# Minimum of two neighbouring score banks by one VectorE instruction, in both attentions

## The chip, the cores and the metric

The kernel runs on one core of a Trainium2 chip. The metric is the device time of one execution in microseconds (us). The engines are TensorE (PE; its weight loads are shown as PEld), VectorE (DVE), ScalarE (ACT), GpSimd (POOL) and SyncE (SP, which issues the DMAs). Each runs its own queue in order, and they meet through semaphores. PE writes PSUM, which has banks of 512 fp32 columns on 128 partitions; DVE and ACT read it.

## The reference

It is one inference step of a two-layer backbone over 128 context tokens and 1024 latent tokens, 1024 wide. Layer 0 has differential attention (4 heads with two softmax maps each) beside an mLSTM, layer 1 has grouped-query attention (16 query heads, 4 key heads). What matters here is the softmax attention over blocks of 128 queries:

```
s = jnp.einsum('bqhgcd,bkhcd->bhgcqk', qi.astype(F32), kf)
p = jnp.einsum('bhgcqk,c->bhgqk', jax.nn.softmax(s, axis=-1), mix)
return jnp.einsum('bhgqk,bkhe->bqhge', p, vf).astype(v.dtype)
```

A block of context queries sees 128 keys; a block of latent queries sees 1152 keys (1024 latent ones and 128 cached ones). Softmax needs the largest score of each row before its exponentials.

## The kernel before

The work is written out by stages, each with one queue per engine: modulation, norm, projections, mLSTM, differential attention (`differential_queries`), output projection and feed-forward of layer 0, then the same for layer 1 with `grouped_queries`. Both attentions go over 9 query tiles of 128 tokens, the first of them context, and over four units in each tile: a head (two maps) in the differential one, a key head with its four query heads (four maps) in the grouped one. Latent tiles are 8, so there are 32 latent units in each.

The scores of a map are computed with negated keys, so the row's largest score is the minimum of what is stored. The 1152 keys are taken in three chunks of 384; a chunk is one PSUM bank of `score_banks`, of which there are four, used in turn without regard to where a map begins. A step of the loop works on three units at once: x (scores, minimum, exponentials), v (the unit before: normalised and turned) and w (two before: product with the values).

- PE, in a written order (`step` in each tensor block): `scores(x, n)` (L1182, L1183; L1549, L1550) waits until the exponentials have read the bank's last content (`e_done`); `turn` (L1195, L1567) transposes blocks of probabilities; `product` (L1209, L1210; L1579, L1580) multiplies with the values. A step begins with chunk 1 of x and ends with chunk 0 of the next unit.
- DVE: `maximum(x, m, ...)` reduces each chunk as its scores come (L1326, L1708) into `chunk_minima`, then their three results into `minus_max` (L1333, L1717). `probs_lo` (L1350, L1724) makes the low halves of the turned probabilities, and one of them stands behind the first chunk of some maps: in the differential attention in map 0, in the grouped one in maps 1, 2 and 3 (the argument `between`). `queries_lo` (L1317, L1695) makes the low halves of the queries of the next unit. `mix` (L1342) joins the two maps, `take_output` (L1357; L1731, L1732) reads the product's bank.
- ACT: three exponentials per map (L1269, L1645), each of one bank, all waiting for `minus_max`; and the high halves (`probs_hi`, L1281, L1656; `queries_hi`, L1259, L1637).
- POOL: sums the rows and scales the probabilities.

The order within each engine is fixed by the program; nothing is planned at run time. A map's three chunks lie in banks that start at `(x.bank + 3m) % 4` in the differential attention (0 or 2 for map 0, 3 or 1 for map 1) and `3m % 4` in the grouped one (0, 3, 2, 1 for maps 0 to 3).

Of the kernel before, what the change touches and what calls it, by code (L numbers as in the profile page):

```python
# [22 lines left out]
ALU = mybir.AluOpType  # L23
AX = mybir.AxisListType

P = 128
# [27 lines left out]
for _name, _n in _SIZES:  # L54
    PAR[_name] = (_at, _at + _n)
    _at += _n
N_PAR = _at


class Link:  # L60
# [12 lines left out]
class Program:  # L73
# [936 lines left out]
    def differential_queries(self, src, keys, values):  # L1010
# [4 lines left out]
        nc = self.nc  # L1015
        M = 4
# [3 lines left out]
        s_done, reduced, m_done, e_done = (self.sem("da_" + x) for x in ("scores", "chunk_min", "minus_max", "exps"))  # L1020
# [5 lines left out]
        class Unit:  # L1026
            def __init__(self, t, h, ctx):
                self.t, self.h, self.ctx = t, h, ctx
                self.groups, self.blocks = (1, 1) if ctx else (3, 3)
                self.chunks, self.width = (1, P) if ctx else (3, CW)  # L1030
                self.n = t * M + h
                self.s = self.n * 2 if ctx else (t - 1) * (6 * M) + (2 * M + 6 * h)
                self.bank = (2 * h if ctx else 6 * h) % 4
                self.tr = self.n if ctx else (t - 1) * (3 * M) + (M + 3 * h)
                self.ring = h if ctx else M + 3 * h
                self.slot = h % 2
# [31 lines left out]
        with ExitStack() as s2:  # L1068
# [4 lines left out]
            second_map = self.sb(s2, "second_map", [P, NT * P])  # L1073
            pT_hi = self.sb(s2, "pT_hi", [P, 3, CW], F32R)
            pT_lo = self.sb(s2, "pT_lo", [P, 3, CW], F32R)
            low = self.sb(s2, "chunk_minima", [P, 2, 3])
            nb = self.sb(s2, "minus_max", [P, 2])
            sums = self.sb(s2, "row_sums", [P, 2, 2, 3])
            total = self.sb(s2, "row_total", [P, 2, 2])
# [19 lines left out]
            with nc.Block() as block:  # L1099
# [213 lines left out]
                @block.vector  # L1313
                def _(dve):
                    def queries_lo(x):
                        dve.wait_ge(q_hi, x.n + 1)
                        nc.vector.tensor_tensor(qT_lo[:, x.slot], qbank[:, 0:2], qT_hi[:, x.slot].bitcast(F32), ALU.subtract).then_inc(q_lo, 1)  # L1317

                    def maximum(x, m, v, w):


                        ch = x.chunks
                        for c in range(ch):
                            n = m * ch + c
                            dve.wait_ge(s_done, x.s + (n + 1))
                            nc.vector.tensor_reduce(low[:, m, c:c + 1], sbank[:, (x.bank + n) % 4, 0:x.width], AX.X, ALU.min).then_inc(reduced, 1)  # L1326
                            if m == 0 and c == 0:
                                probs_lo(w, 0)
                        dve.wait_ge(reduced, x.s + (m + 1) * ch)
                        if v is not None:  # L1330

                            dve.wait_ge(e_done, x.s - v.chunks * (1 - m))
                        nc.vector.tensor_reduce(nb[:, m:m + 1], low[:, m, 0:ch], AX.X, ALU.min).then_inc(m_done, 1)  # L1333

                    def mix(v):

                        if v is None:
                            return
                        dve.wait_ge(scaled, v.n + 1)
                        dve.wait_ge(weighted, v.n + 1)  # L1340
                        cols = slice(0, v.chunks * v.width)
                        nc.vector.scalar_tensor_tensor(out=first_map[:, v.slot, cols], in0=second_map[:, cols], scalar=total[:, v.slot, 1:2],  # L1342
                                                       in1=first_map[:, v.slot, cols], op0=ALU.mult, op1=ALU.add).then_inc(mixed, 1)

                    def probs_lo(v, i):
                        if v is None or i >= v.groups:
                            return
                        dve.wait_ge(pt_hi, v.tr + (i + 1))
                        ring, w = (v.ring + i) % 3, v.blocks * P
                        nc.vector.tensor_tensor(pT_lo[:, ring, 0:w], tbank[:, (v.ring + i) % 2, 0:w], pT_hi[:, ring, 0:w].bitcast(F32),  # L1350
                                                ALU.subtract).then_inc(pt_lo, 1)

                    def take_output(w):
                        dve.wait_ge(o_low_part, w.n + 1)
                        if w.h == 0 and not w.ctx:
                            dve.wait_ge(on_turned, w.t)
                        nc.vector.tensor_tensor(on[:, w.h], obank[:, 0:P], low_part[:], ALU.add).then_inc(o_read, 1)  # L1357

                    def mean_squares(t):
                        dve.wait_ge(squared, t + 1)  # L1360
                        nc.vector.tensor_reduce(st[:, 0], on2[:], AX.X, ALU.add).then_inc(o_reduced, 1)
                        dve.wait_ge(o_reduced, t + 1)
                        nc.vector.tensor_scalar(st[:, 1], st[:, 0], 1.0 / P, EPS, ALU.mult, ALU.add).then_inc(averaged, 1)

                    def tile_lo(t):
                        dve.wait_ge(on_hi, t + 1)
                        cols = slice(t * P, (t + 1) * P) if isinstance(t, int) else bass.ds(t * P, P)
                        nc.vector.tensor_tensor(self.lo[:, 0:M, cols], qbank[:], self.hi[:, 0:M, cols].bitcast(F32), ALU.subtract).then_inc(on_lo, 1)

                    def step(x, v, w, nxt):  # L1370
                        if x is not None:
                            maximum(x, 0, v, w)
                        else:
                            probs_lo(w, 0)
                        if turns_tile(w):
                            mean_squares(w.t - 1)
                        probs_lo(w, 1)
                        mix(v)
                        if x is not None:
                            maximum(x, 1, v, w)  # L1380
                        probs_lo(w, 2)
                        if nxt is not None:
                            queries_lo(nxt)
                        if turns_tile(w):
                            tile_lo(w.t - 1)
                        if w is not None:
                            take_output(w)

                    queries_lo(Unit(0, 0, True))
                    over_steps(dve, step)  # L1390
                    mean_squares(NL)
                    tile_lo(NL)


    def grouped_queries(self, src, keys, values):
# [5 lines left out]
        nc = self.nc  # L1401
        M = 4
# [9 lines left out]
        class Unit:  # L1412
            def __init__(self, t, g, ctx):
                self.t, self.g, self.ctx = t, g, ctx
                self.blocks = 1 if ctx else NB
                self.chunks, self.width = (1, P) if ctx else (3, CW)
                self.n = t * M + g
                self.heads = self.n * M
                self.s = self.n * M if ctx else (t - 1) * (3 * M * M) + (M * M + 3 * M * g)
                self.tr = self.n if ctx else (t - 1) * (M * NB) + (M + NB * g)  # L1420
                self.ring = g if ctx else M + NB * g
                self.sums = self.n * M if ctx else (t - 1) * (3 * M * M) + (M * M + 3 * M * g)
                self.slot = g % 2

        def step_units(t, g, kind):
# [29 lines left out]
        with ExitStack() as s2:  # L1455
# [3 lines left out]
            probs = self.sb(s2, "probs", [P, 2, M, NB * P])  # L1459
            pT_hi = self.sb(s2, "pT_hi", [P, 4, M * P], F32R)  # L1460
            pT_lo = self.sb(s2, "pT_lo", [P, 4, M * P], F32R)
            low = self.sb(s2, "chunk_minima", [P, 2, 3])
            nb = self.sb(s2, "minus_max", [P, 2])
            sums = self.sb(s2, "row_sums", [P, 2, M, 3])
            total = self.sb(s2, "row_total", [P, 2, M])
# [10 lines left out]
            with nc.Block() as block:  # L1476
# [214 lines left out]
                def _(dve):  # L1691
# [5 lines left out]
                    def maximum(x, m, v, between=None):  # L1697


                        if x is None:  # L1700
                            if between is not None:
                                between()
                            return
                        i, ch = m % 2, x.chunks
                        for c in range(ch):
                            n = m * ch + c
                            dve.wait_ge(s_done, x.s + (n + 1))
                            nc.vector.tensor_reduce(low[:, i, c:c + 1], sbank[:, n % 4, 0:x.width], AX.X, ALU.min).then_inc(reduced, 1)  # L1708
                            if c == 0 and between is not None:
                                between()  # L1710
                        dve.wait_ge(reduced, x.s + (m + 1) * ch)

                        if m > 0 and not (x.ctx and x.g == 0 and m == 1):
                            dve.wait_ge(e_done, x.s + ch * (m - 1))
                        elif m == 0 and v is not None:
                            dve.wait_ge(e_done, x.s - v.chunks)
                        nc.vector.tensor_reduce(nb[:, i:i + 1], low[:, i, 0:ch], AX.X, ALU.min).then_inc(m_done, 1)  # L1717

                    def probs_lo(v, i):
                        if v is None or i >= v.blocks:  # L1720
# [678 lines left out]
```

## Time and profile before

| what | us |
|---|---|
| median of three runs (3987.31 to 3989.81) | 3988.17 |
| profiled execution, first to last instruction | 3988.1 |
| PE busy | 3424.4 (86%) |
| DVE busy | 1966.0 (49%) |
| POOL busy | 1820.2 (46%) |
| ACT busy | 1161.0 (29%) |
| reductions of a chunk, L1708, 400 instructions | 211.2 busy, mean 541 ns, 66.3 idle before them |
| exponentials of a bank, L1645, 400 instructions | 224.5 busy, mean 572 ns, 54.9 idle before them |

The shares are means over stages of very different kind. The differential attention lies at about 889 to 1195 us from the start of the span, the grouped one at about 2447 to 2991. "Idle before" is time in which the engine waited in front of these instructions. A timeline row gives start, duration, engine, line, operation and tiles; a start is the time from the first instruction of the span. Consecutive instructions overlap by the part that is filled and drained, so the step from one start to the next is shorter than a duration.

### The profile page before, as it was taken

Reading aid. Unit: us, or ns where it says so; the run is one execution under the profiler, and the core shown is the slowest. Engines: PE = TensorE matmul, PEld = TensorE weight load, DVE = VectorE, ACT = ScalarE, POOL = GpSimd, SP = SyncE. Lnnn points to the kernel's source line nnn. Section 1 sums busy time; section 2 is a strip of 40 time slices with the busy share of each in tenths; the row PEclk is TensorE's granted clock in tenths of the full one; section 3 lists DMA queues with packets and bytes.
Section 4 is the critical chain, followed back from the end, with each engine's and each line's share of the span. In section 5 each row is a group of like instructions: output and inputs, shape, how many; then the busy total and the mean of one; then the engine's idle time right before and its main releaser. Section 6 shows DMA issues by size and latency. Waiting matters only on the chain. (4 is left out here: it accounts for less than half of the span.)

```text
span 3988.1 us, 52620 instructions
## 1 busy us (share of the span) xinstructions
PE 3424.4 (86%) x17646; PEld 2961.2 (74%) x17646; DVE 1966.0 (49%) x3464; ACT 1161.0 (29%) x2474; POOL 1820.2 (46%) x1700
## 2 busy tenths in 40 slices
PE   7789993647768799999999686888888799999998
PEld 2377873536666699999998574777777699999998
DVE  7764115677772433333333675888883433333333
ACT  5611001146650310110110313888870310110110
POOL 0053102536551245545545354888871245545545
PEclk9899996859998899999999796999999899999999
DMA  8612212020002111110110212000002110110111
GB/s 331 253 69 98 87 45 77 5 94 17 15 7 90 50 44 34 53 42 32 53 42 1 103 61 78 17 16 16 18 1 90 53 43 32 53 42 32 53 42 48
DMA packets 118990, 232.74 MB, mean 58 GB/s; under 512 B 64064, under 2 KB 71360, under 8 KB 108736
## 3 DMA queue, kind: packets, MB, share of 16 engines
q1 hardware_dynamic: 118880, 231.33, 17.0%
q8 instruction: 62, 1.02, 0.1%
q14 instruction: 48, 0.39, 0.0%
HBM read 197.74 MB, written 34.34 MB: 58 GB/s over the span
## 5 line engine op out<-in xcount | busy, mean ns | idle before, releaser
L812 POOL TENSOR_TENSOR x<-x,ff_gated 128x512 f32<-128x512 f32 x396 | 512.1, 1293 | 320.1 <-DVE ff_gated L897 296.6
L806 POOL TENSOR_TENSOR ff_lo<-ff_raw,ff_hi 128x1024 fp32r<-128x1024 f32 x132 | 329.0, 2499 | 547.2 <-ACT ff_hi L773 547.0
L897 DVE TENSOR_TENSOR ff_gated<-ff_y_banks,gate_tokens 128x512 f32<-128x512 f32 x396 | 273.8, 691 | 412.6 <-PE ff_y_banks L871 411.2
L610 PE MATMUL tile_sum<-w_hi,tokens_hi 128*128 128x512 f32 x1008 | 405.1, 402 | 68.5 <-DVE w_lo L641 45.0
L773 ACT ACTIVATE ff_hi<-ff_raw 128x1024 fp32r<-128x1024 f32 x132 | 137.9, 1061 | 1118.7 <-PE ff_y_banks L871 720.5
L886 DVE TENSOR_TENSOR ff_silu<-ff_silu,ff_up_banks 128x384 f32<-128x384 f32 x132 | 72.5, 550 | 718.2 <-PE ff_up_banks L842 718.2
L611 PE MATMUL tile_sum<-w_lo,tokens_hi 128*128 128x512 f32 x1008 | 403.0, 400 | 0.0
L612 PE MATMUL tile_sum<-w_hi,tokens_lo 128*128 128x512 f32 x1008 | 402.3, 399 | 0.0
L838 PE MATMUL ff_gate_banks<-tokens_hi,ff_hi 128*128 128x384 f32 x1056 | 354.6, 336 | 19.4 <-POOL ff_lo L806 19.4
L839 PE MATMUL ff_gate_banks<-tokens_lo,ff_hi 128*128 128x384 f32 x1056 | 354.1, 335 | 0.0
L839 PE MATMUL ff_up_banks<-tokens_lo,ff_hi 128*128 128x384 f32 x1056 | 353.2, 334 | 0.0
L838 PE MATMUL ff_up_banks<-tokens_hi,ff_hi 128*128 128x384 f32 x1056 | 352.9, 334 | 0.0
L869 PE MATMUL ff_y_banks<-ff_hi,ff_hidden_hi 128*128 128x512 f32 x792 | 310.3, 392 | 9.1 <-DVE ff_hidden_lo L890 9.1
L870 PE MATMUL ff_y_banks<-ff_lo,ff_hidden_hi 128*128 128x512 f32 x792 | 310.2, 392 | 0.0
L871 PE MATMUL ff_y_banks<-ff_hi,ff_hidden_lo 128*128 128x512 f32 x792 | 310.0, 391 | 0.0
L1509 POOL TENSOR_TENSOR probs<-probs,row_total 128x1152 f32<-128x1152 f32 (+1 forms) x144 | 276.1, 1918 | 11.3
L610 PEld LDWEIGHTS tile_sum<-w_hi,tokens_hi 128*128 128x128 f32 x1008 | 194.5, 193 | 116.9 <-DVE w_lo L641 47.2
L1708 DVE TENSOR_REDUCE chunk_minima<-score_banks 128x1 f32<-128x384 f32 (+1 forms) x400 | 211.2, 541 | 66.3 <-PE score_banks L1550 64.5
L842 PE MATMUL ff_gate_banks<-tokens_hi,ff_lo 128*128 128x384 f32 x1056 | 240.6, 335 | 0.0
L1645 ACT ACTIVATE probs<-score_banks,minus_max 128x384 f32<-128x384 f32 (+1 forms) x400 | 224.5, 572 | 54.9 <-PE turn_banks L1567 31.5
L842 PE MATMUL ff_up_banks<-tokens_hi,ff_lo 128*128 128x384 f32 x1056 | 239.6, 334 | 0.0
L611 PEld LDWEIGHTS tile_sum<-w_lo,tokens_hi 128*128 128x128 f32 x1008 | 194.2, 193 | 44.5
(254 smaller groups left out, 7481.8 us busy)
## 6 DMA issues: line engine op xcount, KB each, us to landing
ff_raw<-in_w_ffn SPq DMA_DIRECT2D x132, 512.0 KB, 3.5
mod_raw<-in_w_mod SPq DMA_DIRECT2D x48, 1024.0 KB, 6.9
scratch_mixer_in<-tile_out SPq DMA_DIRECT2D x90, 256.0 KB, 2.0
w_raw<-in_w_in_even SPq DMA_DIRECT2D x14, 1024.0 KB, 6.4
q_double<-scratch_mixer_in SPq DMA_DIRECT2D x72, 128.0 KB, 2.3
w_raw<-in_w_in_odd SPq DMA_DIRECT2D x6, 1024.0 KB, 6.6
x<-in_x SPq DMA_DIRECT2D x9, 512.0 KB, 7.4
q_double<-scratch_mixer_in SPq DMA_DIRECT2D x72, 64.0 KB, 2.0
```

The costliest lines, as they stand in the source:

```text
L610: nc.tensor.matmul(acc, self.hi[:, k, mine], w_hi, start=(k == 0), stop=False)
L611: nc.tensor.matmul(acc, self.hi[:, k, mine], w_lo, start=False, stop=False)
L612: mm = nc.tensor.matmul(acc, self.lo[:, k, mine], w_hi, start=False, stop=(k == KB - 1))
L806: pool.tensor_tensor(lo[:, u], raw[:, slot], hi[:, u].bitcast(F32), ALU.subtract).then_inc(lo_done, 1)
L812: pool.tensor_tensor(self.x[:, t, cols], self.x[:, t, cols], y[:, m % YB], ALU.add).then_inc(added, 1)
L838: nc.tensor.matmul(acc[:, n, 0:TC], wh, self.hi[:, k, cols], start=(k == 0), stop=False)
L839: nc.tensor.matmul(acc[:, n, 0:TC], wh, self.lo[:, k, cols], start=False, stop=False)
L842: mm = nc.tensor.matmul(acc[:, n, 0:TC], wl, self.hi[:, k, cols], start=False, stop=(k == KB - 1))
L869: nc.tensor.matmul(ybank[:, half], hid_hi[:, b, mine], hi[:, 4 + b, cols], start=(b == 0), stop=False)
L870: nc.tensor.matmul(ybank[:, half], hid_hi[:, b, mine], lo[:, 4 + b, cols], start=False, stop=False)
L871: mm = nc.tensor.matmul(ybank[:, half], hid_lo[:, b, mine], hi[:, 4 + b, cols], start=False, stop=(b == 1))
L1509: pool.tensor_tensor(mine, mine, sum_.broadcast_to([P, x.blocks * P]), ALU.mult).then_inc(scaled, 1)
```

## The change

For a map of three chunks, two chunks in neighbouring banks are reduced by one instruction over a two-bank view (`AX.XY`), the third alone. Which two: the first two, unless the map starts in bank 3 (banks 3, 0, 1), where they are the last two. The pair waits for the scores of its second bank. The `probs_lo` that stood behind the first chunk's reduction now stands behind the first part, be it a pair or a single. `minus_max` is then the minimum of two values in place of three, and the counts of the semaphore `reduced` follow (`x.low`, `x.parts`). The exponentials stay one bank each, and so does everything on PE. The same in both attentions:

```
+def bank_parts(chunks, bank):
+    if chunks == 1:
+        return [(0, 1)]
+    return [(0, 1), (1, 2)] if bank == 3 else [(0, 2), (2, 1)]
...
-                        ch = x.chunks
-                        for c in range(ch):
-                            n = m * ch + c
-                            dve.wait_ge(s_done, x.s + (n + 1))
-                            nc.vector.tensor_reduce(low[:, m, c:c + 1], sbank[:, (x.bank + n) % 4, 0:x.width], AX.X, ALU.min).then_inc(reduced, 1)
-                            if m == 0 and c == 0:
+                        first_bank = (x.bank + m * x.chunks) % 4
+                        for i, (c, cnt) in enumerate(bank_parts(x.chunks, first_bank)):
+                            bank = (first_bank + c) % 4
+                            dve.wait_ge(s_done, x.s + (m * x.chunks + c + cnt))
+                            nc.vector.tensor_reduce(low[:, m, i:i + 1], sbank[:, bank:bank + cnt, 0:x.width], AX.XY, ALU.min).then_inc(reduced, 1)
+                            if m == 0 and i == 0:
                                 probs_lo(w, 0)
-                        dve.wait_ge(reduced, x.s + (m + 1) * ch)
+                        dve.wait_ge(reduced, x.low + (m + 1) * x.parts)
...
-                        nc.vector.tensor_reduce(nb[:, m:m + 1], low[:, m, 0:ch], AX.X, ALU.min).then_inc(m_done, 1)
+                        nc.vector.tensor_reduce(nb[:, m:m + 1], low[:, m, 0:x.parts], AX.X, ALU.min).then_inc(m_done, 1)
```

## Rows read from the trace of the kernel before

**Rows 1.** Both attentions by stretch: length, busy us of each engine (instructions), clock, DMA.
```profile
889.00:1195.00 306.00, 221.07 (x1378) 190.10 (x1378) 229.68 (x505) 181.64 (x580) 178.32 (x305) 0.94 0.07 15
2447.00:2991.00 544.00, 470.30 (x2690) 385.45 (x2690) 453.39 (x942) 429.29 (x1163) 440.11 (x614) 0.97 0.07 16
```

**Rows 2.** Waits (total us, times, longest): grouped, 2600 to 2900; last line differential, 960 to 1160.
```profile
DVE chunk_minima L1708 <- PE score_banks L1550: 35.5, 57, 0.7
PE turn_banks L1567 <- DVE qT_lo L1695: 11.4, 19, 0.6
ACT probs L1645 <- DVE minus_max L1717: 9.4, 19, 0.5
...
PE o_bank L1209 <- DVE pT_lo L1350: 36.5, 22, 2.1
```

**Rows 3.** Timeline of DVE in the grouped attention: start, duration, engine, line, operation.
```profile
2706.00 1.48 DVE L1708 TENSOR_REDUCE chunk_minima<-score_banks 128x1 f32<-128x384 f32 x3
...
2711.80 0.16 DVE L1717 TENSOR_REDUCE minus_max<-chunk_minima 128x1 f32<-128x3 f32 x1
2712.05 0.69 DVE L1724 TENSOR_TENSOR pT_lo<-turn_banks,pT_hi 128x512 fp32r<-128x512 f32 x1
2712.73 0.69 DVE L1695 TENSOR_TENSOR qT_lo<-turn_banks,qT_hi 128x512 fp32r<-128x512 f32 x1
...
2715.78 0.56 DVE L1708 TENSOR_REDUCE chunk_minima<-score_banks 128x1 f32<-128x384 f32 x1 [0.70 <-PE score_banks L1550]
...
2719.19 0.56 DVE L1708 TENSOR_REDUCE chunk_minima<-score_banks 128x1 f32<-128x384 f32 x1 [0.50 <-PE score_banks L1550]
2719.78 0.16 DVE L1717 TENSOR_REDUCE minus_max<-chunk_minima 128x1 f32<-128x3 f32 x1
2719.88 0.69 DVE L1724 TENSOR_TENSOR pT_lo<-turn_banks,pT_hi 128x512 fp32r<-128x512 f32 x1
```

**Rows 4.** Timeline of PE and ACT in the same step.
```profile
2714.15 0.34 PE L1550 MATMUL score_banks<-keys_stacked,qT_lo 128*128 128x384 f32 x1
...
2717.57 0.34 PE L1550 MATMUL score_banks<-keys_stacked,qT_lo 128*128 128x384 f32 x1
...
2719.98 0.57 ACT L1645 ACTIVATE probs<-score_banks,minus_max 128x384 f32<-128x384 f32 x1
```

**Rows 5.** Timeline of DVE in the differential attention, units 0, 1 and 2.
```profile
1043.69 0.16 DVE L1333 TENSOR_REDUCE minus_max<-chunk_minima 128x1 f32<-128x3 f32 x1
...
1047.20 0.16 DVE L1333 TENSOR_REDUCE minus_max<-chunk_minima 128x1 f32<-128x3 f32 x1
...
1049.69 0.55 DVE L1326 TENSOR_REDUCE chunk_minima<-score_banks 128x1 f32<-128x384 f32 x1
...
1051.67 0.16 DVE L1333 TENSOR_REDUCE minus_max<-chunk_minima 128x1 f32<-128x3 f32 x1
...
1059.62 0.16 DVE L1333 TENSOR_REDUCE minus_max<-chunk_minima 128x1 f32<-128x3 f32 x1
```

**Rows 6.** Timeline of PE there: the second half of each score's pair of matmuls.
```profile
1041.62 0.33 PE L1183 MATMUL score_banks<-keys_stacked,qT_lo 128*128 128x384 f32 x1
...
1046.04 0.34 PE L1183 MATMUL score_banks<-keys_stacked,qT_lo 128*128 128x384 f32 x1
...
1049.94 0.33 PE L1183 MATMUL score_banks<-keys_stacked,qT_lo 128*128 128x384 f32 x1
...
1057.80 0.33 PE L1183 MATMUL score_banks<-keys_stacked,qT_lo 128*128 128x384 f32 x1
```

**Rows 7.** One subtraction by DVE at two widths: duration ns min/median/max, first and last start.
```profile
L1724 DVE TENSOR_TENSOR pT_lo<-turn_banks,pT_hi x292: 678/690/694, 2455.9 to 2990.6; 128x512 fp32r<-128x512 f32 x146
L1350 DVE TENSOR_TENSOR pT_lo<-turn_banks,pT_hi x100: 278/557/559, 895.5 to 1191.1; 128x384 fp32r<-128x384 f32 x96, 128x128 fp32r<-128x128 f32 x4
```

**Rows 8.** A stretch of the differential attention, columns as in rows 1.
```profile
1065.60:1069.30 3.70, 3.70 (x18) 3.47 (x16) 0.71 (x2) 1.95 (x6) 3.26 (x6) 0.56 0.00 0
```

**Rows 9.** A matmul in it, from the timeline.
```profile
1067.81 0.52 PE L1183 MATMUL score_banks<-keys_stacked,qT_lo 128*128 128x384 f32 x1
```

More of the change, by code:

```diff
@@ L1032, in __init__ @@
                 self.s = self.n * 2 if ctx else (t - 1) * (6 * M) + (2 * M + 6 * h)
+                self.parts = 1 if ctx else 2
+                self.low = self.n * 2 if ctx else (t - 1) * (4 * M) + (2 * M + 4 * h)
                 self.bank = (2 * h if ctx else 6 * h) % 4
@@ L1075, in differential_queries @@
             pT_lo = self.sb(s2, "pT_lo", [P, 3, CW], F32R)
-            low = self.sb(s2, "chunk_minima", [P, 2, 3])
+            low = self.sb(s2, "chunk_minima", [P, 2, 2])
             nb = self.sb(s2, "minus_max", [P, 2])
@@ L1422, in __init__ @@
                 self.sums = self.n * M if ctx else (t - 1) * (3 * M * M) + (M * M + 3 * M * g)
+                self.parts = 1 if ctx else 2
+                self.low = self.n * M if ctx else (t - 1) * (2 * M * M) + (M * M + 2 * M * g)
                 self.slot = g % 2
@@ L1461, in grouped_queries @@
             pT_lo = self.sb(s2, "pT_lo", [P, 4, M * P], F32R)
-            low = self.sb(s2, "chunk_minima", [P, 2, 3])
+            low = self.sb(s2, "chunk_minima", [P, 2, 2])
             nb = self.sb(s2, "minus_max", [P, 2])
@@ L1704, in maximum @@
                         i, ch = m % 2, x.chunks
[L1705 to L1709, printed above, removed]
+                        for j, (c, cnt) in enumerate(bank_parts(x.chunks, m * ch % 4)):
+                            bank = (m * ch + c) % 4
+                            dve.wait_ge(s_done, x.s + (m * ch + c + cnt))
+                            nc.vector.tensor_reduce(low[:, i, j:j + 1], sbank[:, bank:bank + cnt, 0:x.width], AX.XY, ALU.min).then_inc(reduced, 1)
+                            if j == 0 and between is not None:
                                 between()
-                        dve.wait_ge(reduced, x.s + (m + 1) * ch)
+                        dve.wait_ge(reduced, x.low + (m + 1) * x.parts)
                         if m > 0 and not (x.ctx and x.g == 0 and m == 1):
@@ L1716, in maximum @@
                             dve.wait_ge(e_done, x.s - v.chunks)
-                        nc.vector.tensor_reduce(nb[:, i:i + 1], low[:, i, 0:ch], AX.X, ALU.min).then_inc(m_done, 1)
+                        nc.vector.tensor_reduce(nb[:, i:i + 1], low[:, i, 0:x.parts], AX.X, ALU.min).then_inc(m_done, 1)
                     def probs_lo(v, i):
```

## The prediction

> **What bounds the kernel now.** Outside the two attentions the code is the same, so everything is decided in two stretches of the trace. The busy time by stretch comes first [rows 1]: VectorE (DVE) is busy 230 of the 306 us of the differential attention and 453 of the 544 us of the grouped one, TensorE (PE) 221 and 470. No engine is full in either, so instructions in fewer number need not mean less time; what counts is the loop of waits that closes on itself once a step.
>
> The waits of 300 us in the grouped attention (some 19 steps) come next [rows 2]. DVE waits 57 times, three times a step and 0.6 us each, for a score bank: the reader is to see that DVE arrives early and the scores come late. In the other direction ACT waits for the minimum (19 times) and PE for the low halves of the next queries (19 times). So DVE has spare time, and yet three of its results a step are waited for at once.
>
> The loop is then read from the timeline of one step, 2715.3 to 2731.3, the same as the one before [rows 3, 4]. Chunks are numbered 0 to 11 in a step (four maps of three). The last chunk of map 2 reaches DVE at 2715.78; its minimum releases map 2's exponentials; their first one frees the bank of chunk 10, which ends at 2717.57 + 0.34 = 2717.91; after chunk 11 DVE reduces map 3's last chunk (2719.19), the minimum at 2719.78 releases the exponentials at 2719.98; these free the banks of the following unit's chunks, and PE's order (scores, turns, products) leads to the turned queries, the low halves at 2712.73 (one step earlier in these rows), the turn of the probabilities, chunk 7 (ends 2714.15 + 0.34 = 2714.49), chunk 8 and map 2's last chunk again. Every piece added on this loop is added once a step. How long DVE stood before each of these is in brackets behind the row: 0.70 and 0.50 us for the scores.
>
> In the differential attention DVE's and ACT's work alternate: the minimum of map 1 at 1047.20 starts the exponentials and the low half of the last probabilities; PE waits for that half [rows 2], multiplies, turns, and then computes the next unit's chunk 1, which ends at 1049.94 + 0.33 = 1050.27; DVE begins the next unit's chunk 0 at 1049.69 [rows 5, 6].
>
> **The change, priced.** Removed: in each of 32 latent units, four instructions in the grouped attention (one per map) and two in the differential one, 192 in all; a context unit has one chunk and keeps its form. Added: no work, but each pair now waits for its second bank, and whatever stood between its two halves moves behind both.
>
> What is one pair? The trace has none. One reduction of 384 columns lasts 0.56 us and three back to back take 1.48 us, so the next starts 0.46 us on [rows 3]; I take the same overlap of 0.09 for other DVE instructions. The same subtraction takes 0.690 us on 512 columns and 0.557 on 384 [rows 7], 1.04 ns a column, so 384 further columns are 0.40 us. I take a pair as 0.95 us, and 0.86 to the start of the next instruction: 0.06 us less of DVE's time than two reductions in a row. The bounds are two reductions with nothing saved (1.10 us) and two in a row less their whole fixed part of 0.15 (0.86 us); the value taken is nearest to the two rows of one instruction at two widths.
>
> Grouped attention, in one step:
> - Map 0, pair then single: its three reductions stand back to back at 2706.00 with all scores ready, -0.06 us, and its minimum isn't waited for. Nothing.
> - Map 1, single then pair (its first chunk lies in bank 3). The map's last chunk is one of the three that DVE waits for. The pair can't start sooner than that single did, and takes 0.40 us more, so the minimum moves from 2711.80 to 2712.20. Its exponentials don't feel it: ACT waits for a minimum only once a step, and that is map 2's. The low half at 2712.05 starts 0.10 behind the minimum at the earliest (2719.78 to 2719.88), at 2712.30, and the queries' low half 0.60 later at 2712.90: +0.17 us on the loop.
> - Map 2, pair then single. The pair waits for chunk 7: 2714.49 + 0.17 + 0.03. Then 0.86, then the low half of the probabilities that used to fill the wait (0.60 us to the next), and only then chunk 8's reduction: 2716.15 in place of 2715.78, though its scores were ready at about 2715.9. The loop is now +0.37.
> - Map 3, pair then single. The pair waits for chunk 10: 2717.91 + 0.37 + 0.03 = 2718.31; 0.86 and 0.60 later the last reduction starts at 2719.77 in place of 2719.19. The loop is now +0.58. The exponentials at 2719.98 followed the minimum's end by 0.04, so nothing there absorbs it.
> The low halves that move back by up to 1.5 us are next needed by products or turns later still, except where said. 32 steps x 0.58 = 18.6 us.
>
> Differential attention, a query tile of four units:
> - Unit 1: the pair of map 0 waits for chunk 1, 1050.27 + 0.04, then 0.86, then the low half (0.48 to the next), and chunk 2 with the step to the minimum 0.60: 1052.25, where it was 1051.67, +0.58. Chunk 1 itself can't come sooner: it is 3.07 us behind the minimum at 1047.20 by PE's path. The moved low half holds up PE's turn and products by 1.0 us, but chunk 4, which waits for an exponential anyway, comes to the same +0.58. Map 1 (pair first) gives 0.06 back: +0.52.
> - Unit 0: chunk 1 ends at 1041.95 and the minimum goes from 1043.69 to 1041.99 + 0.86 + 0.48 + 0.60 = 1043.93, +0.24. In map 1 the pair is the last part and waits for chunk 5 (1046.38 + 0.24); 0.04 + 0.95 + 0.04 later, at 1047.65, comes the minimum of 1047.20: +0.45 in all.
> - Unit 2: chunk 1 ends at 1058.13, minimum 1060.11 in place of 1059.62, +0.49; map 1's chunks stand ready and give 0.07 back: +0.42.
> - Unit 3 follows the turned output tile, all scores of its map 0 stand ready, and both maps together give back 0.09.
> Sum 0.45 + 0.52 + 0.42 - 0.09 = 1.30 us a tile, 8 tiles: 10.4 us.
>
> The sum is 18.6 + 10.4 = 29.0 us. The profiled span is 3988.1 us and the median of the runs 3988.17, so span and time are the same here: 3988.1 + 29.0 = 4017 us.
>
> The trace's own price of a second instruction is 0.06 us once they overlap. The Trainium skill (Vector Engine (DVE) Microarchitecture Reference, Measured stream behaviour on trn2) gives about 75 ns per instruction after queue overlap; the trace nearly agrees, and 192 x 0.075 = 14 us of gain, to a time of 3974, is what one would forecast by that rule alone. It counts instructions and not what each has to wait for; where DVE is not the bound it has no say.
>
> **The rivals.**
> - *DVE is the bound, faster.* If its queue set the pace, each of the 192 pairs would give 0.06 us (11.5 us, 3977), or 0.15 if the whole fixed part went (29 us, 3959). For it: its share is high and in the differential attention reductions stand back to back. Against it: 57 waits for scores in 300 us. It decides only where both banks stand full before DVE is free, as in unit 3 of each tile.
> - *No more than one attention pays.* If a second path in the other absorbs the delay (ACT's queue in the grouped one, for instance), it is +18.6 or +10.4: 3999 to 4007. Against it: ACT follows the minimum of maps 2 and 3 at once.
> - *TensorE's clock falls too.* In the differential attention the granted clock is 0.56 over 1065.6 to 1069.3 [rows 8], and the wait of 2.1 us for DVE [rows 2] stands before it. A score's matmul there takes 0.52 us in place of 0.33 [rows 6, 9], the lower of the two levels (1.2 in place of 2.4 GHz). The change lengthens PE's waits in the other units and adds one before the third turn. Chunk 1's two matmuls and six turns a third as wide would be 0.38 + 0.38 = 0.76 us longer on DVE's loop; in three units of eight tiles that is 18 us more, 4035. Against it: the grant stands at 0.94 over the whole stretch [rows 1], so most waits don't bring it down.
> - *The pair saves nothing (1.10 us).* Three pairs on the grouped loop and eight in a tile: 0.15 x (96 + 64) = 24 us more, 4041.
> - *It does nothing*, gains and losses within 0.2%: that needs both loops to have slack that the waits deny.
>
> **How the numbers follow.** Forecast 4017: 0.63. One attention only: 0.12. Clock: 0.11. Dear pair: 0.05. Nothing: 0.04. Faster: 0.05. A change under 0.2% (8 us) can't be told from none here. So faster 0.05, same 0.05, slower 0.90. Around the forecast stand 4010 to 4024 for the small readings; the range that holds 8 in 10 goes down to 4004, half of the one-sided case, and up to 4036, past the clock's.
>
> **What would show it.** Steps of 16.5 us in the grouped attention where they are 15.9, tiles of 37.3 us in the differential one where they are 36; 192 reductions of 128x768 at 0.95 us; longer waits of DVE for the scores, in both attentions; the low half right behind the first pair; fewer busy us on DVE in a longer span. I am wrong if the pairs start as early as the first singles did, if map 2's minimum is not later against chunk 7, or if the time is lower.

## The result, and the profile after

The changed kernel takes 4021.55 us (median of 4 runs, 4020.56 to 4023.72), the kernel before 3988.99 beside it (4 runs, 3987.31 to 3990.77): a ratio of 1.0083, 95% interval 1.0069 to 1.0097. It is 32.6 us slower. The forecast was 4017.

First the two attentions by stretch in the changed kernel's profile, between starts and ends that contain them; columns as in [rows 1].

```profile
889.00:1205.00 316.00, 224.90 (x1368) 193.18 (x1368) 225.59 (x439) 182.46 (x580) 177.29 (x304) 0.93 0.06 15
2447.00:3030.00 583.00, 484.97 (x2727) 388.77 (x2728) 445.90 (x833) 440.97 (x1178) 442.47 (x616) 0.96 0.08 18
```

VectorE has 833 instructions in the second stretch against 942 in [rows 1] and is busy 7.5 us less, in a stretch that had to be drawn longer. Its waits for the scores, over the same 300 us as in [rows 2], went from 35.5 to 57.1 us:

```profile
DVE chunk_minima L1719 <- PE score_banks L1561: 57.1, 55, 1.3
```

The reductions by shape, from the groups of instructions (busy us, mean ns of one, then idle before them and its releaser):

```profile
L1719 DVE TENSOR_REDUCE chunk_minima<-score_banks 128x1 f32<-128x768 f32 x128 | 122.3, 956 | 102.3 <-PE score_banks L1561 102.3
L1719 DVE TENSOR_REDUCE chunk_minima<-score_banks 128x1 f32<-128x384 f32 x128 | 70.2, 548 | 0.5 <-PE score_banks L1561 0.5
L1335 DVE TENSOR_REDUCE chunk_minima<-score_banks 128x1 f32<-128x768 f32 x64 | 61.1, 954 | 17.8 <-PE score_banks L1192 17.7
```

Nearly all waiting now stands in front of the pairs; the single ones find their bank full. One step of the grouped attention on VectorE, which answers to [rows 3]:

```profile
2719.61 0.68 DVE L1706 TENSOR_TENSOR qT_lo<-turn_banks,qT_hi 128x512 fp32r<-128x512 f32 x1
2721.40 0.96 DVE L1719 TENSOR_REDUCE chunk_minima<-score_banks 128x1 f32<-128x768 f32 x1 [1.10 <-PE score_banks L1561]
2722.27 0.68 DVE L1735 TENSOR_TENSOR pT_lo<-turn_banks,pT_hi 128x512 fp32r<-128x512 f32 x1
2722.87 0.55 DVE L1719 TENSOR_REDUCE chunk_minima<-score_banks 128x1 f32<-128x384 f32 x1
2723.45 0.15 DVE L1728 TENSOR_REDUCE minus_max<-chunk_minima 128x1 f32<-128x2 f32 x1
...
2725.02 0.96 DVE L1719 TENSOR_REDUCE chunk_minima<-score_banks 128x1 f32<-128x768 f32 x1 [0.78 <-PE score_banks L1561]
2725.89 0.68 DVE L1735 TENSOR_TENSOR pT_lo<-turn_banks,pT_hi 128x512 fp32r<-128x512 f32 x1
2726.49 0.55 DVE L1719 TENSOR_REDUCE chunk_minima<-score_banks 128x1 f32<-128x384 f32 x1
...
2734.43 0.96 DVE L1719 TENSOR_REDUCE chunk_minima<-score_banks 128x1 f32<-128x768 f32 x1 [1.27 <-PE score_banks L1561]
2735.42 0.15 DVE L1728 TENSOR_REDUCE minus_max<-chunk_minima 128x1 f32<-128x2 f32 x1
...
2736.13 0.68 DVE L1706 TENSOR_TENSOR qT_lo<-turn_banks,qT_hi 128x512 fp32r<-128x512 f32 x1
```

The first pair and single are those of map 2, the next two those of map 3, and the pair at 2734.43 closes the map 1 that follows. The reader is to see four things. The pair lasts 0.96 us and the next instruction starts 0.87 behind it. The low half (`pT_lo`) that used to stand in the wait now runs after it. The single behind it starts without a wait, that is late: its scores were there. And from one low half of the queries to the next it is 2736.13 - 2719.61 = 16.52 us, where it was 15.95 (the medians of the later steps are 16.52 and 15.95).

The differential attention, map 0 of unit 2 on VectorE, in the place of the last of [rows 5]:

```profile
1066.65 0.29 DVE L1366 TENSOR_TENSOR o_tokens<-o_bank,o_low_part 128x128 f32<-128x128 f32 x1 [1.20 <-ACT o_low_part L1296]
1067.54 0.96 DVE L1335 TENSOR_REDUCE chunk_minima<-score_banks 128x1 f32<-128x768 f32 x1 [0.60 <-PE score_banks L1192]
1068.42 0.55 DVE L1359 TENSOR_TENSOR pT_lo<-turn_banks,pT_hi 128x384 fp32r<-128x384 f32 x1
1068.88 0.55 DVE L1335 TENSOR_REDUCE chunk_minima<-score_banks 128x1 f32<-128x384 f32 x1
```

A wait of 0.60 us has appeared where VectorE used to start chunk 0 at once. The tiles of this attention must be compared at the same granted clock, since a tile takes longer when TensorE ran part of it at the lower level. Two tiles of the kernel before, then three of the changed one, measured between the low halves of two output tiles (length, busy us of each engine, granted clock, DMA):

```profile
960.89:996.05 35.16, 25.14 (x169) 21.68 (x168) 27.63 (x59) 21.73 (x69) 21.35 (x38) 1.00 0.07 15
996.05:1032.72 36.67, 26.66 (x169) 23.21 (x168) 27.64 (x60) 21.89 (x69) 22.44 (x41) 0.95 0.06 14
```
```profile
1114.85:1151.36 36.51, 25.17 (x170) 21.70 (x168) 27.29 (x51) 21.76 (x69) 21.36 (x37) 1.00 0.06 14
966.30:1003.75 37.45, 26.67 (x170) 23.21 (x169) 27.30 (x51) 21.88 (x69) 21.31 (x37) 0.96 0.06 14
1151.36:1189.87 38.51, 27.59 (x168) 24.37 (x168) 27.25 (x52) 21.94 (x69) 22.29 (x40) 0.91 0.00 1
```

At a full clock it is 36.51 against 35.16, +1.35 us. The mean of seven tiles went from 35.69 to 37.29, +1.60; the quarter of a microsecond between the two is in tiles of a lower granted clock. Unit by unit, from the last minimum of one unit to that of the next in these two tiles, the change costs 0.59 us in unit 0, 0.49 in unit 1, 0.41 in unit 2 and -0.12 in unit 3.

### The profile page after: what moved, and what is told of

The parts are those of the page before. It is cut to its first block and busy times, and to the rows that moved or that the text cites. A ratio compares the mean times of both kernels' runs of the same rounds, so it can differ in the third digit from the quotient of the medians.

```text
span 4018.8 us, 52428 instructions
## 1 busy us (share of the span) xinstructions
PE 3433.8 (85%) x17646; PEld 2963.9 (74%) x17646; DVE 1944.4 (48%) x3272; ACT 1165.8 (29%) x2474; POOL 1818.1 (45%) x1700
## 3 DMA queue, kind: packets, MB, share of 16 engines
q8 instruction: 62, 1.02, 0.1%
## 5 line engine op out<-in xcount | busy, mean ns | idle before, releaser
L1719 DVE TENSOR_REDUCE chunk_minima<-score_banks 128x1 f32<-128x768 f32 (+2 forms) x272 | 194.1, 724 | 105.6 <-PE score_banks L1561 105.6
L619 PEld LDWEIGHTS tile_sum<-w_hi,tokens_lo 128*128 128x128 f32 x1008 | 194.4, 193 | 44.8
```

Of the source, the lines that this page charges most:

```text
L619: mm = nc.tensor.matmul(acc, self.lo[:, k, mine], w_hi, start=False, stop=(k == KB - 1))
```

## The experiments

"Step" is the median time between two low halves of the queries in the grouped attention, "tiles" the mean of seven in the differential one, both from each run's trace. Ratios are to the kernel before on the same chip. e5, e6, e7 and e9 ran once, to be read in the trace. One trace stands behind each step and each mean of tiles: the steps repeat within 0.02 us where the grouped attention is the same, but the tiles do not. Six traces (before, e1, e5, e6, e7, e9) have the same differential attention, and their means go from 35.51 to 35.90.

| kernel | step | tiles | ratio, 95% interval |
|---|---|---|---|
| before | 15.95 | 35.69 | |
| changed | 16.52 | 37.29 | 1.0083 (1.0069 to 1.0097) |
| e1 grouped only | 16.51 | 35.90 | 1.0042 (1.0027 to 1.0056) |
| e2 differential only | 15.95 | 37.66 | 1.0045 (1.0028 to 1.0062) |
| e3 low half first | 16.10 | 37.54 | 1.0046 (1.0030 to 1.0063) |
| e4 two instructions | 16.71 | 38.23 | 1.0118 (1.0101 to 1.0135) |
| e5 map 1 only | 16.11 | 35.71 | one run |
| e6 map 2 only | 16.16 | 35.65 | one run |
| e7 map 3 only | 16.16 | 35.51 | one run |
| e8 full banks only | 15.94 | 36.38 | 1.0014 (1.0005 to 1.0023) |
| e9 grouped, low half first | 15.95 | 35.69 | one run |
| e10 e8 without unit 3's map 0 | 15.96 | 35.29 | 0.9991 (0.9982 to 1.0000) |
| e11 unit 3's low half first | 15.95 | 35.21 | 1.0000 (0.9991 to 1.0009) |

In the diffs a map's plan is s (three singles), a (pair, single) or b (single, pair). The changed kernel is `abaa` for the four grouped maps and, for the differential units 0 to 3, `ab aa ab aa`.

**The two halves, e1 and e2.**

```
-PLAN_D = ['ab', 'aa', 'ab', 'aa']      (e1)
+PLAN_D = ['ss', 'ss', 'ss', 'ss']
-PLAN_G = 'abaa'                        (e2)
+PLAN_G = 'ssss'
```

> The change in the grouped attention alone; the differential one keeps one reduction per bank. Theory (every delay of a minimum on the loop of waits is paid once a step): steps of 16.52 us in the grouped attention where they were 15.94, and +18.6 us over the kernel before (0.47%), 4007 to 4008 us. Rival (one of the two attentions pays for all): the grouped one pays either nothing or the whole 32 us.

> The change in the differential attention alone. Theory: +10.4 us by my sum, 3999 to 4000 us; the span of this attention grew by about 13 us in the changed kernel's trace, so up to 4002. Grouped steps stay at 15.94 us. With the run of the grouped one alone it should add up to the whole change (+32.5 us); if it falls short of the 13 us, what is over the 10.4 is not from this edit.

Measured 4008.03 and 4009.39 us beside 3992.35, +0.42% and +0.45%; the sum, 0.87%, is the whole change's 0.83% within the intervals. The grouped step is 16.51 in e1 and 15.95 in e2: each attention pays for its own edit, and the rival that only one pays is out. e2's cost, 18 us with an interval from 11 to 25, is over the 10.4 us of my sum and over the 13 us that I allowed: this expectation missed. Its seven tiles all lie at a granted clock of 0.95, where those of before are at 0.94 to 1.00. The code of its differential attention is that of the changed kernel, whose mean is 37.29 against 37.66 here, so the clock differs from one execution to another.

**The order without the saving, e4.** Two instructions behind the pair's wait (`SPLIT` is set in this kernel alone):

```
 dve.wait_ge(s_done, x.s + (m * ch + c + cnt))
-nc.vector.tensor_reduce(low[:, i, j:j + 1], sbank[:, bank:bank + cnt, 0:x.width], AX.XY, ALU.min).then_inc(reduced, 1)
+for k, n in ([(0, 1), (1, 1)] if SPLIT and cnt == 2 else [(0, cnt)]):
+    one = (bank + k) % 4
+    nc.vector.tensor_reduce(low[:, i, at:at + 1], sbank[:, one:one + n, 0:x.width], AX.XY, ALU.min).then_inc(reduced, 1)
+    at += 1
```

> The changed kernel with each pair written as two reductions of one bank each, behind the same wait for the second bank and ahead of the same low half: the waits and the order without the saving. Theory: the longer wait is what costs and the shared instruction gives 0.06 us back, so this is slower still: 3 x 0.06 more a grouped step (16.70 us) and 0.06 for each of 64 pairs in the differential one, about +10 us over the changed kernel, 4031 us. Rival (reading two banks by one instruction is what costs): at or below the changed kernel's 4021.5 us.

The step is 16.71 where 16.70 was expected. The ratio of 1.0118 is 14 us over the changed kernel's, where about 10 were expected. VectorE in a grouped step, and then a differential tile of this kernel:

```profile
2717.62 1.02 DVE L1739 TENSOR_REDUCE chunk_minima<-score_banks 128x1 f32<-128x384 f32 x2 [1.10 <-PE score_banks L1575]
2718.56 0.68 DVE L1757 TENSOR_TENSOR pT_lo<-turn_banks,pT_hi 128x512 fp32r<-128x512 f32 x1
```
```profile
1009.88:1046.89 37.01, 25.12 (x169) 21.68 (x168) 27.81 (x60) 21.72 (x69) 20.27 (x33) 1.00 0.06 14
```

Two in a row take 1.02 us and 0.94 to the next start, the pair 0.96 and 0.87. A tile at full clock takes 37.01 against the changed kernel's 36.51, 0.50 for eight pairs, 0.06 each. The mean of e4's tiles is 38.23, with granted clocks down to 0.88; that is where the rest of the 14 us can be. So the shared instruction does give back its 0.06 us; the wait and the order cost, not the two-bank read.

**One map at a time, e5, e6, e7.** `PLAN_G = 'sbss'`, `'ssas'` and `'sssa'`, all singles in the differential attention.

> The kernel before, with the pair in map 1 of the grouped attention alone (single, then the last two chunks). Read by the time between two low halves of the queries. Theory: +0.17 us a step through the low half of the queries, 16.11 us. Rival (a term that has slack): 15.94.

> The kernel before, with the pair in map 2 of the grouped attention alone (first two chunks, then the low half, then the last). Theory: +0.20 us a step, 16.14 us. If only its place behind map 1 made it cost, 15.94.

> The kernel before, with the pair in map 3 of the grouped attention alone. Theory: +0.21 us a step, 16.15 us; the three single terms should add up to the 0.58 of the whole change. If the terms hide one another, their sum is above 0.58.

Steps of 16.11, 16.16 and 16.16 us: +0.16, +0.21 and +0.21 over 15.95, in sum 0.58 where the whole has 0.57. The terms add; no one hides another. Map 3 alone, on VectorE:

```profile
2718.78 0.96 DVE L1739 TENSOR_REDUCE chunk_minima<-score_banks 128x1 f32<-128x768 f32 x1 [0.78 <-PE score_banks L1575]
2719.65 0.68 DVE L1757 TENSOR_TENSOR pT_lo<-turn_banks,pT_hi 128x512 fp32r<-128x512 f32 x1
2720.25 0.55 DVE L1739 TENSOR_REDUCE chunk_minima<-score_banks 128x1 f32<-128x384 f32 x1
2720.83 0.16 DVE L1750 TENSOR_REDUCE minus_max<-chunk_minima 128x1 f32<-128x2 f32 x1
```

Behind the wait for chunk 10 the pair, the low half and the last chunk's reduction stand without a gap, and then comes the minimum that ACT waits for.

**The low half ahead of the pair, e3 and e9.** `LOW_FIRST` is set in these two and in e11; e3 has the changed kernel's plans, e9 has `asaa` in the grouped attention and singles in the differential one.

```
+early = LOW_FIRST and cnt == 2 and j == 0
+if early and between is not None:
+    between()
 dve.wait_ge(s_done, x.s + (m * ch + c + cnt))
...
-if j == 0 and between is not None:
+if j == 0 and between is not None and not early:
     between()
```

> The changed kernel, but the low half that stands behind the first part of a map is issued ahead of it where the first part is a pair, so that it fills the wait for the second bank. Theory: in the grouped attention only map 1's 0.17 us a step stays (16.11 us a step, +5.4 us), maps 2 and 3 cost nothing; in the differential one about 0.9 of 1.3 us a tile stays, since this low half waits for ACT (+7.3 us). 4001 to 4002 us. Rival (it is the pair's own length and not what was moved behind it): little changes, 4015 us or more.

> Grouped attention alone: pairs in maps 0, 2 and 3, three singles in map 1 (the one whose pair would come last), and the low half of maps 2 and 3 ahead of the pair. Theory: nothing is left of the cost, since each pair ends before the map's last chunk has come: 15.95 us a step, as before. If the pair costs by its length, 16.2 or more.

In the grouped attention both came out as expected, 16.10 and 15.95. In e3 the pair and the last single each have a wait of their own again, as the trace shows:

```profile
2716.95 0.68 DVE L1720 TENSOR_TENSOR qT_lo<-turn_banks,qT_hi 128x512 fp32r<-128x512 f32 x1
2717.55 0.68 DVE L1757 TENSOR_TENSOR pT_lo<-turn_banks,pT_hi 128x512 fp32r<-128x512 f32 x1
2718.74 0.96 DVE L1739 TENSOR_REDUCE chunk_minima<-score_banks 128x1 f32<-128x768 f32 x1 [0.51 <-PE score_banks L1575]
2720.00 0.56 DVE L1739 TENSOR_REDUCE chunk_minima<-score_banks 128x1 f32<-128x384 f32 x1 [0.30 <-PE score_banks L1575]
```

e9 has pairs in three of four maps and its step is that of the kernel before. But e3 as a whole missed: 1.0046 and not 1.0032, which is what 4001 to 4002 us would be. Its differential tiles take 37.54 us. Up to unit 2's last minimum a tile is as worked out, 32.08 us against 31.12 before, +0.96 for an expected 0.9. The stretch from there to the low half of the output tile takes 4.03 us at full clock, in the kernel before and in the changed one. In e3 it takes 5.46 to 5.47 in five of the seven tiles: TensorE runs its products at the lower level at once behind its wait of 2.0 us. In the changed kernel's first four tiles the clock falls over 1 us behind that wait, and the stretch takes 4.76 to 5.04; in four tiles of the kernel before it takes 4.77 to 5.56.

```profile
1075.30 0.58 PE L1226 MATMUL o_bank<-values_hi_lo,pT_hi 128*128 128x256 f32 x1 [2.02 <-DVE pT_lo L1374]
1075.68 0.42 PE L1227 MATMUL o_bank<-values_hi_lo,pT_lo 128*128 128x256 f32 x1
```

So I had priced the order and not the clock. Why the fall comes in nearly every tile of e3, and so early, was not separated.

**Only where both banks are full, e8 and e10.** `PLAN_G = 'asss'`; `PLAN_D = ['ss', 'sa', 'sb', 'aa']` in e8 and `['ss', 'sa', 'sb', 'sa']` in e10.

> Pairs only where the trace shows both banks full before VectorE is free: map 0 of the grouped attention, and in the differential one map 1 of units 1 and 2 and both maps of unit 3. Theory: the grouped step stays at 15.94 us (map 0's minimum isn't waited for), the differential tiles lose 0.2 us each, 8 x 0.22 = 1.8 us: 3987 us, not to be told from before. Rival (VectorE is the bound): 64 pairs at 0.06 to 0.15 us, 4 to 10 us faster.

> Pairs where both banks are full, as in e8_ready_only, but unit 3's map 0 of the differential attention keeps its three singles, so that the low half behind its first chunk comes as early as before and TensorE's wait for it is 1.6 us again and not 2.1. Theory: the extra falls of the granted clock in e8_ready_only came from that longer wait; tiles of 37.75 us disappear, full-clock tiles take 34.9 us (35.1 before), and the whole is within 0.1% of before, on the fast side if anything. Rival (the tiles at 0.91 come by chance, or from any pair): they appear here too, and the time is again some 0.14% above before.

e8 missed: it is slower, 1.0014 with an interval from 1.0005. Where the clock is full it does what was worked out, 34.86 us a tile against 35.12 to 35.18 in the traces whose differential attention is that of before: 0.07 us for each of the four pairs in it. But two tiles take 37.75 at a granted 0.91, and the last one is at 0.91 too:

```profile
1039.30:1074.16 34.86, 25.45 (x172) 21.96 (x170) 27.36 (x55) 21.76 (x69) 20.44 (x33) 1.00 0.07 15
1074.16:1111.91 37.75, 28.05 (x170) 24.74 (x168) 27.54 (x55) 21.98 (x69) 22.58 (x41) 0.91 0.06 14
```
```profile
1076.44 0.60 PE L1212 MATMUL turn_banks<-params,first_map 128*128 128x128 f32 x3 [2.10 <-DVE pT_lo L1374]
```

The last row is what TensorE did before: in unit 3 it waits for the low half that now stands behind the pair, 2.1 us, where the kernel before waits 1.7 at most; 0.4 us on, the clock falls. With that one map back to singles (e10) the wait is 1.73 at most, no fall stands at this place, no tile is at 0.91, three of seven take 34.91 to 34.92 (the fence is one), and the ratio is 0.9991:

```profile
1001.21:1036.13 34.92, 25.65 (x172) 22.04 (x170) 27.41 (x56) 21.75 (x69) 20.41 (x34) 1.00 0.07 15
```
```profile
1038.01 0.55 PE L1212 MATMUL turn_banks<-params,first_map 128*128 128x128 f32 x3 [1.70 <-DVE pT_lo L1374]
```

The two differ by 0.23% in their ratios, with intervals that don't meet, for one instruction shared in 8 units; each was compared with the kernel before on its own chip, and the chips were two different ones. So it takes the low half behind unit 3's pair for these extra falls to come. The length of the wait alone does not decide: the third tile of e8 has 2.11 us and no fall there.

e8 also shows that VectorE isn't the bound of the grouped attention: with one instruction less in each step the step is 15.94 us, as before. In the differential one its pairs do give back their 0.07 us at full clock, and the lower clock takes more than that.

**A version meant to beat both, e11.** `PLAN_D = ['ss', 'sa', 'sb', 'aa']`, `PLAN_G = 'asaa'`, low halves first.

> A version meant to beat both: the grouped attention as in e9_grouped_low_first, the differential one as in e8_ready_only but with the low half ahead of the pair in unit 3's map 0, so that TensorE's wait for it is some 1.25 us in place of 1.6 (before) and 2.1 (e8). Theory: grouped steps 15.95 us; differential tiles 34.86 us at full clock (35.13 before) and no more falls of the clock than before: 2 to 5 us faster than before, 0.05 to 0.12%. Rival: the falls don't depend on this wait, and tiles of 37.75 us come back as in e8_ready_only, 0.1% slower.

TensorE's wait in unit 3 fell to 1.24 us at most, tiles at full clock take 34.85 to 34.92, none is at 0.91; the ratio is 1.0000 (0.9991 to 1.0009). The gain of a few microseconds that I expected was not measured. Ahead of the attentions this trace is 3.3 us later than that of before (the first minimum starts at 893.67 against 890.33), in code that is the same, nearly as much as what the tiles save (0.48 x 8 = 3.8 us). e10 is the fastest version, 0.09% below the kernel before by its ratio, and its interval touches 1.

## Why the prediction was right

- *The pair's price.* Taken as 0.95 us and 0.86 to the next start; measured 0.956 and 0.87. The bound of 1.10 (nothing saved) is out by that, and by e4.
- *Grouped attention, +0.58 a step.* Measured 16.52 - 15.95 = 0.57. Map by map 0.17, 0.20 and 0.21 were forecast, and e5 to e7 gave 0.16, 0.21 and 0.21. Map 0's pair was priced at nothing: e8's step is 15.94.
- *Differential attention, +1.30 a tile.* At full clock 1.35. By units 0.45, 0.52, 0.42 and -0.09 were forecast, and 0.59, 0.49, 0.41 and -0.12 were measured: unit 0 was priced 0.14 too low, and small errors of the other sign hid part of it. In all it paid more than the 10.4 us: 1.60 x 8 = 12.8 by the mean of the tiles. The rest is clock, the rival that I held at 0.11 and priced at 18 us: it came in small, about 0.25 a tile, 2 us in all in this trace. In e2, with the same code, it is 0.62 a tile (37.66 - 36.51, less 35.69 - 35.16), 5 us in all. That the mean tile of 37.29 is the 37.3 of the forecast is luck: I had written 36 for a tile of the kernel before, which is 35.69, and had no clock in the sum. The clock, and the scatter of code outside the attentions (the medians of the two kernels differ by 32.6 us, their profiled spans by 30.7), is what stands between 4017 and 4021.6.
- *The moved low half.* Forecast as holding up the turn by about 1.0 us without moving chunk 4. The changed trace has a wait of 0.80 us for it before the third turn, and TensorE's scores wait 1.0 us for the exponentials of the first map in the whole attention, where it was 12.7 us. That fits a turn that came so late that chunk 4 no longer had to wait; unit 1's 0.49 us says that it came no later than that.
- *The loop of waits.* e9 is the test of it: pairs in three of four maps and no cost in the step, since nothing on the loop is later.
- *The rivals.* VectorE as the bound is out by e8 in the grouped attention and by the longer time in the whole; the one-sided case by e1 and e2. The Trainium skill (Vector Engine (DVE) Microarchitecture Reference, Measured stream behaviour on trn2) gives about 75 ns per instruction after queue overlap. The trace has 0.06 to 0.07 us, near to it, but as a forecast of the time the rule had the wrong sign.

## What to carry to other kernels

Before two instructions are made one, ask what the joined one must wait for, and what stood between the two. Here 0.06 us of engine time was bought with up to 0.4 us of a later result and a filler (the low half) that lost its gap; in the grouped attention pairs cost nothing once the filler ran ahead of them and the map whose pair would come last was left alone. In the differential one the filler ran ahead in e3 and 0.96 us a tile stayed. An engine that waits three times a step had no use for fewer instructions.

## What I had not expected of the hardware

In the differential attention the granted clock falls to its lower level for a few microseconds at a time, and where it does so depends on more than the wait before it. Behind the pair in unit 3's map 0 (changed kernel, e2, e4, e8) there are 16 tiles in which TensorE waits 2.09 to 2.18 us before its first turn. In 11 of them the clock falls within 1 us of that turn, in 5 it does not. The tile of 36.51 us above, at 1.00 from end to end, is one of the five:

```profile
1117.13 0.55 PE L1204 MATMUL turn_banks<-params,first_map 128*128 128x128 f32 x3 [2.10 <-DVE pT_lo L1359]
```

In the traces with three singles in that map, or with the low half ahead of its pair, the wait is 1.73 us at most and no fall stands there. The same code falls there in one tile of seven in the changed kernel and in five of seven in e2; what decides between them is open. Such a fall costs about 1.2 us (in e2 37.75 against 36.51). So an edit that saves 0.27 us a tile at full clock (e8) was 0.14% slower in the whole.
